# Prompt attention of a hybrid decoder layer: the compressed branch formed per unit inside the steps, the bias table loaded by slots

## The chip, the core and the metric

The kernel runs on one core of one Trainium2 chip. The metric is device time in microseconds (us) of one execution, lower is better. The kernel before took 3111.39 us, the median of three runs (3107.76 to 3112.82).

The core has five engines with a program each: TensorE (PE) multiplies matrices, with its weight loads shown apart (PEld); VectorE (DVE), ScalarE (ACT) and GpSimd (POOL) work element by element; SyncE (SP) issues the DMA transfers. They wait for each other by semaphores. Matmuls write to PSUM, eight banks of 512 float32 columns; `ps[:, k, ...]` in the code is bank k.

## What is computed

One inference step of one decoder layer, for a prompt of 512 tokens and a sample group of 8 sequences with 8 tokens each: norm, a joint input projection, sparse attention next to a state-space mixer, an output projection, and a gated feed-forward block. The change touches the attention of the prompt. It has 16 query heads of 64 elements in 4 KV groups, and each head adds three branches: compressed keys (31 blocks of 32 tokens), selected blocks, and a window. All three take their bias from one table by the distance of query and key.

```python
def nsa_block(q, gate, q_pos, kc, vc, c_end, imp_map, k_sel, v_sel, kw, vw, kw_pos, rel_table):
    dist_c = q_pos[:, None] - c_end[None, :]
    bias_c = table[rel_bucket(dist_c)].transpose(0, 2, 3, 1)[None]
    s_c = jnp.einsum('btgrd,bngd->btgrn', q, kc).astype(jnp.float32) * SCALE + bias_c
    p_c = masked_softmax(s_c, (dist_c >= 0)[None, :, None, None, :])
    o_c = jnp.einsum('btgrn,bngd->btgrd', p_c.astype(vc.dtype), vc).astype(jnp.float32)
    ...
    s_s = jnp.einsum('btgrd,btgksd->btgrks', q, ks).astype(jnp.float32) * SCALE + bias_s
    ...
    s_w = jnp.einsum('btgrd,bkgd->btgrk', q, kw).astype(jnp.float32) * SCALE + bias_w
    ...
    o = (gate[:, :, 0, :, :, None] * o_c + gate[:, :, 1, :, :, None] * o_s
         + gate[:, :, 2, :, :, None] * o_w)
```

Of 512 prompt tokens there are 8 blocks of 64, and the 8 best are selected, so for the prompt the selected branch is plain causal attention over its own keys.

## The kernel before

Each engine's program is written out by hand, in the order in which it runs; nothing reorders it. The layer is cut into phases. The phases that matter here are, in order of time: the loads for the sample group's compressed blocks, the sample attention, the prompt attention, the output projection. At `join` all engines wait for the end of a phase.

**The bias rows.** PE forms `bias_rows` in SBUF, 16 partitions (one per head) of 656 elements. SP stores it with one DMA, L544, sixteen times over, to DRAM (`bias_scratch`, `rb` in the code). In SP's queue that DMA stands among the loads of cached rows for the sample group (`cmp_rows`, L564, eight DMAs for each of nine rounds `k`, the first being the prompt's): it is issued at the head of round 3 (of 0 to 8), when `bias_rows_ready` is set. At the head of round 7 SP waits until it has landed (`rb_stored`) and reads the sample group's small tables back, 16 DMAs each at L550 and L551. During the last rounds of the sample attention SP reads the prompt's bias table, `bias_p` (`TT` in the code): 128 partitions, 16 heads, 512 elements, row p shifted by p, in 32 DMAs of 128 KB (L581). A slot is four heads and takes eight of them, one for each 16 partitions; the slots go in the order 1, 2, 3, 0.

**The prompt attention.** A unit U is a pair of heads, `8*(U//4) + U%4` and that plus 4, of two KV groups; there are 8 units. A step S is one block of 128 queries of one unit, so there are 4 steps (i = 0 to 3) in a unit and 32 in all; step i has 128*(i+1) keys. A step has four parts x: two heads, first for the selected and then for the window branch, in PSUM banks 0 to 3. The loops of the engines run over S, each engine some steps behind another:

- PE: `p_scores(S)` (L2204, K^T by q), `p_transposes(S-2)` (probabilities, L2217, and the compressed ones of that step, L2224), `p_values(S-3)` (L2238, and L2242 for the compressed ones). An f32 matmul leaves two records in the trace. Before the loop there are eight matmuls of 512 columns that nobody reads, and three before S = 1 and before S = 2 (`keep_busy`, L1751).
- DVE: `scores_min(S)` (add the bias, row minimum, L1459), then `probs_normed(S-1)` (sums, reciprocals, and the scaling by gates for two of the four parts, L1467 to L1472). In every fourth step it copies the unit's result out of PSUM (L749).
- ACT: the exponentials of step S (L975), between them the copies of the transposed probabilities of S-2 from PSUM (L986, L989).
- POOL: the scaling of the other two parts (L1703).

**The compressed branch** is done for all 16 heads ahead of the loop. PE forms 64 matmuls of 31 columns (L2191) into four banks when K^T is in SBUF (`kp_evac`). DVE waits for the whole of `bias_p` (`ld_TT` at 512, that is 32 DMAs), fills a tensor `bias_c` (`cmb`) with the mask value (L1429), copies the bias of the 31 block ends into it (L1433, four copies), then for four groups of heads adds it to the scores, takes the minimum, clamps it and subtracts (L1438 to L1441, `C_sub`). ACT takes the exponentials (L970). DVE's `compressed_probs`, after the minima of step 0, forms sums and reciprocals and scales (L1446 to L1450, `C_p`). PE waits for all four `C_sub` before its first `p_scores`, and for all four `C_p` before the first compressed transposes.

```python
            join(dve, 4)
            dve.wait_ge(ld_TT, 512)
            dve.memset(cmb[:], MASKED).then_inc(v_ready, 1)
            ...
            keep_busy(4, 8)
            pe.wait_ge(C_sub, 4)
            for S in range(NSTEP + 3):
                if 1 <= S <= 2:
                    keep_busy(5, 3)
```

Of the kernel before, what the change touches and what calls it, by code (L numbers as in the profile page):

```python
# [34 lines left out]
NCMP = 31  # L35
# [65 lines left out]
def build(nc, A, O):  # L101
    ctx = ExitStack()
    with ctx:
# [170 lines left out]
        rb = nc.dram_tensor("bias_scratch", (NH, 16, BL), F32).ap()  # L274
        gsc = nc.dram_tensor("gate_scratch", (128, 24), F32).ap()
# [63 lines left out]
        cmb = at("bias_c", [128, NH, 4, NCMP], RA + 32768)  # L339
# [3 lines left out]
        cm = at("cmp_softmax_small", [128, NH, 4], RX + 7680)  # L343
        KTp = at("K_T_prompt", [128, 2, 2, 512], XF)
        scp = [at(f"scores_p{i}", [128, 4, 512], RA + 49152 + 8192 * i if i < 2 else XF + 11520) for i in range(3)]
        ld_TT, kp_mm, kp_evac = sem("ld_TT"), sem("kp_mm"), sem("kp_evac")
        P_mm, P_min, P_exp, P_p, P_T, P_Te, P_pv, P_o = [sem("pa_" + x) for x in ("scores", "min", "exp", "probs", "pT_mm", "pT_evac", "pv", "o_evac")]
        C_mm, C_sub, C_exp, C_p = [sem("pa_c_" + x) for x in ("scores", "shifted", "exp", "probs")]
# [63 lines left out]
        def _(sp):  # L412
# [128 lines left out]
            for k, s in enumerate(CORD):  # L541
                if k == 3:
                    sp.wait_ge(rb_ready, 1)
                    sp.dma_start(rb, brow[:].unsqueeze(1).broadcast_to([NH, 16, BL])).then_inc(rb_stored, 16)  # L544
                if k == 7:
                    sp.wait_ge(rb_stored, 16)
                    sp.wait_ge(gsc_stored, 16 * 3 * NB)
                    sp.wait_ge(cmp_set, 2)
                    for h in range(NH):
                        sp.dma_start(sb_[8 * h:8 * h + 8, 0, :], dram(rb, h * 16 * BL + 8, [[BL - 1, 8], [1, 512]])).then_inc(ld_b, 16)  # L550
                        sp.dma_start(nb[8 * h:8 * h + 8, 56:64], dram(rb, h * 16 * BL + BX, [[BL - 1, 8], [1, 8]])).then_inc(ld_b, 16)  # L551
                    sp.dma_start(gsm_[:], gsc).then_inc(ld_b, 16)
# [200 lines left out]
        def _(act):  # L753
# [379 lines left out]
        def _(dve):  # L1133
# [293 lines left out]
            dve.wait_ge(ld_TT, 512)  # L1427

            dve.memset(cmb[:], MASKED).then_inc(v_ready, 1)  # L1429
            dve.wait_ge(v_ready, 3)  # L1430
            for i in range(4):
                n = 7 + 8 * i
                last = dve.tensor_copy(cmb[:, :, i, 0:n], TT[:, :, 415 - 128 * i:512:16])  # L1433
            ch(last)
            for b in range(4):
                B = slice(4 * b, 4 * b + 4)
                dve.wait_ge(C_mm, b + 1)
                ch(dve.tensor_tensor(pcp[:, B], ps[:, b, 0:496].rearrange("p (h i n) -> p h i n", h=4, i=4), cmb[:, B], ALU.add))  # L1438
                ch(dve.tensor_reduce(cm[:, B], pcp[:, B], AX.X, ALU.min))
                ch(dve.tensor_scalar(cm[:, B], cm[:, B], CLAMP, None, ALU.min))  # L1440
                dve.tensor_tensor(pcp[:, B], pcp[:, B], bc(cm[:, B], [128, 4, 4, NCMP]), ALU.subtract).then_inc(C_sub, 1)  # L1441
            def compressed_probs():
                for b in range(4):
                    B = slice(4 * b, 4 * b + 4)
                    dve.wait_ge(C_exp, b + 1)
                    ch(dve.tensor_reduce(cm[:, B], pcp[:, B], AX.X, ALU.add))  # L1446
                    ch(dve.tensor_scalar(cm[:, B], cm[:, B], TINY, None, ALU.max))
                    ch(dve.reciprocal(cm[:, B], cm[:, B]))
                    ch(dve.tensor_tensor(cm[:, B], cm[:, B], gdt[:, 0:4, B].rearrange("p i h -> p h i"), ALU.mult))
# [996 lines left out]
```

## Time and profile before

| | before |
|---|---|
| median of the runs | 3111.39 us |
| profiled execution | 3113.56 us |
| its span, first to last instruction | 3111.8 us |
| mean granted clock of TensorE | 0.981 |
| PE busy | 2992.3 us (96%) |
| PEld busy | 2796.7 us (90%) |
| DVE busy | 1101.2 us (35%) |
| ACT busy | 1012.9 us (33%) |
| POOL busy | 1122.0 us (36%) |
| HBM read and written, over the span | 94 GB/s |

Busy time is an average over all phases. What one phase is limited by has to be read in that phase: in the timeline of its engines, with the idle time ahead of an instruction and what ended it, and in the chain of work that ended last, which is followed back from the end of the program through whatever released each step. The granted clock is 1.0 at 2.4 GHz and 0.5 at 1.2 GHz.

### The profile page before, as it was taken

To read this page: it belongs to the slowest core of one execution; us is meant where nothing else is said; L and a number is where in the kernel's file an instruction comes from. 1 tells how busy PE (TensorE), PEld (TensorE's weight loads), DVE (VectorE), ACT (ScalarE), POOL (GpSimd) and SP (SyncE) were. 2 spreads that over 40 slices of the span, in tenths; PEclk is the share of its full clock that TensorE was granted. 3 is DMA by queue.
4 is the path that set the end of the run, shared out by engine and by line. 5 is a ranking of instruction groups with operands and counts; after the bars stand their busy time and mean duration, and the time that the engine had idled before them with its cause. 6 is when DMAs were issued, how large, how long until landed. Compare 5 with 4: busy or idle time off the path is not lost.

```text
span 3111.8 us, 57668 instructions
## 1 busy us (share of the span) xinstructions
PE 2992.3 (96%) x22398; PEld 2796.7 (90%) x22398; DVE 1101.2 (35%) x1885; ACT 1012.9 (33%) x1979; POOL 1122.0 (36%) x910
## 2 busy tenths in 40 slices
PE   8999999988987889998999999999999999999998
PEld 7999977776955658997999999999999999999998
DVE  3155330027435553126222222222222233434444
ACT  4222322244343663226222222222222223434433
POOL 2444323343010223335434434434434443344333
PEclk9999999998998899998999999999999999999999
DMA  6333343331555004433222222222222222222234
GB/s 189 84 81 81 85 129 91 92 90 39 108 177 109 1 2 135 152 107 106 81 82 83 81 81 84 81 82 84 81 81 84 81 81 81 83 83 81 81 109 143
DMA packets 385851, 285.39 MB, mean 92 GB/s; under 512 B 95603, under 2 KB 322003, under 8 KB 384396
## 3 DMA queue, kind: packets, MB, share of 16 engines
q1 hardware_dynamic: 383620, 279.04, 31.8%
q10 hardware_dynamic: 2112, 4.72, 0.4%
q8 instruction: 80, 1.31, 0.2%
q14 instruction: 39, 0.32, 0.0%
HBM read 259.98 MB, written 31.97 MB: 94 GB/s over the span
## 4 chain that ended last, share of the span: by engine, by line
PE 85%; ACT 4%; DVE 4%; issue 3%; SPq 3%; POOL 1%; DMA 0%; POOLq 0%; DVEq 0%; ACTq 0%; PEldq 0%
PE ps L2375 17%; PE ps L1770 15%; PE ps L1772 15%; PE ps L1771 14%; PE ps L2273 7%; PE ps L1830 3%; PE ps L1831 3%; PE ps L1832 3%; SPq L564 2%; PE ps L2238 1%; PE ps L2204 1%; ACT scores_p L975 1%; ACT pT_prompt L986 1%; PE ps L2128 1%; PE ps L2217 1%
## 5 line engine op out<-in xcount | busy, mean ns | idle before, releaser
L1712 POOL TENSOR_TENSOR w_lo<-w_raw,w_hi 128x512 fp32r<-128x512 f32 x572 | 740.3, 1294 | 1108.1 <-ACT w_hi L1080 626.6
L1770 PE MATMUL ps<-hT_hi,w_hi 128*128 128x288 f32 x3520 | 1048.7, 298 | 1.0 <-DVE hT_lo L1143 0.6
L1771 PE MATMUL ps<-hT_lo,w_hi 128*128 128x288 f32 x3520 | 1041.5, 296 | 0.0
L1772 PE MATMUL ps<-hT_hi,w_lo 128*128 128x288 f32 x3520 | 1037.8, 295 | 0.0
L1772 PEld LDWEIGHTS ps<-hT_hi,w_lo 128*128 128x128 f32 x3520 | 665.9, 189 | 0.0
L1770 PEld LDWEIGHTS ps<-hT_hi,w_hi 128*128 128x128 f32 x3520 | 662.4, 188 | 3.0 <-DVE hT_lo L1143 0.8
L1771 PEld LDWEIGHTS ps<-hT_lo,w_hi 128*128 128x128 f32 x3520 | 664.0, 189 | 0.0
L1080 ACT ACTIVATE w_hi<-w_raw 128x512 fp32r<-128x512 f32 x328 | 208.3, 635 | 813.9 <-PE ps L1772 813.9
L1645 POOL TENSOR_TENSOR w_lo<-w_raw,w_hi 128x512 fp32r<-128x512 f32 x176 | 233.1, 1324 | 416.9 <-ACT w_hi L760 416.9
L760 ACT ACTIVATE w_hi<-w_raw 128x512 fp32r<-128x512 f32 x258 | 162.9, 631 | 611.1 <-PE ps L1772 229.6
L743 DVE TENSOR_TENSOR act_lo<-ffn_act_T,act_hi 128x576 fp32r<-128x576 f32 x172 | 218.2, 1269 | 320.0 <-ACT act_hi L736 319.9
L2375 PE MATMUL ps<-act_hi,w_hi 128*128 128x288 f32 x1376 | 294.9, 296 | 1.8 <-DVE ffn_out_T L1593 1.2
L2375 PE MATMUL ps<-act_hi,w_lo 128*128 128x288 f32 x1376 | 294.8, 296 | 0.0
L2375 PE MATMUL ps<-act_lo,w_hi 128*128 128x288 f32 x1376 | 294.5, 296 | 0.0
L2375 PEld LDWEIGHTS ps<-act_hi,w_hi 128*128 128x128 f32 x1376 | 221.7, 189 | 2.6 <-issue 2.6
L2375 PEld LDWEIGHTS ps<-act_lo,w_hi 128*128 128x128 f32 x1376 | 221.8, 189 | 0.0
L2375 PEld LDWEIGHTS ps<-act_hi,w_lo 128*128 128x128 f32 x1376 | 221.7, 189 | 0.0
L734 ACT ACTIVATE w_hi<-w_raw 128x512 fp32r<-128x512 f32 x172 | 109.0, 634 | 338.2 <-PE ps L2375 334.2
L1830 PE MATMUL ps<-w_hi,hT_hi 128*128 128x512 f32 (+1 forms) x400 | 159.2, 398 | 0.7 <-ACT zs L687 0.7
L1560 DVE TENSOR_TENSOR ffn_xr<-ps,rs_rows_sb 128x288 f32<-128x288 f32 x43 | 19.7, 459 | 393.4 <-PE ps L1772 393.4
L1831 PE MATMUL ps<-w_hi,hT_lo 128*128 128x512 f32 (+1 forms) x400 | 156.5, 391 | 0.0
L1832 PE MATMUL ps<-w_lo,hT_hi 128*128 128x512 f32 (+1 forms) x400 | 155.6, 389 | 0.0
(385 smaller groups left out, 3615.3 us busy)
## 6 DMA issues: line engine op xcount, KB each, us to landing
w_raw<-in_ffn_w_gate SPq DMA_DIRECT2D x172, 256.0 KB, 2.9
w_raw<-in_ffn_w_up SPq DMA_DIRECT2D x172, 256.0 KB, 2.9
w_raw<-in_ffn_w_down SPq DMA_DIRECT2D x172, 256.0 KB, 3.0
w_raw<-in_w_in SPq DMA_DIRECT2D x144, 256.0 KB, 2.8
w_raw<-in_w_out SPq DMA_DIRECT2D x64, 256.0 KB, 3.2
w_raw<-in_w_in SPq DMA_DIRECT2D x64, 128.0 KB, 2.8
cmp_rows<-in_cache_kv SPq DMA_DIRECT2D x64, 128.0 KB, 3.1
kv_rows<-in_cache_kv SPq DMA_DIRECT2D x32, 256.0 KB
```

The lines of the kernel that those rows point to most:

```text
L743: dve.tensor_tensor(a_lo[:, v % 2, :], src, a_hi[:, v % 2, :].bitcast(F32), ALU.subtract).then_inc(alo_done, 1)
L1080: act.activation(w_hi[:, j % 2, :], w_raw[:, (U_FFN + j) % 4, :], ACT.Copy).then_inc(hi_done, 1)
L1645: pool.tensor_tensor(w_lo[:, j % 2, :], w_raw[:, j, :], w_hi[:, j % 2, :].bitcast(F32), ALU.subtract).then_inc(lo_done, 1)
L1712: pool.tensor_tensor(w_lo[:, u % 2, :], w_raw[:, u % 4, :], w_hi[:, u % 2, :].bitcast(F32), ALU.subtract).then_inc(lo_done, 1)
L1770: pe.matmul(o, W[0], X[0], start=(k == 0), stop=False)
L1771: pe.matmul(o, W[0], X[1], start=False, stop=False)
L1772: i = pe.matmul(o, W[1], X[0], start=False, stop=(k == KT - 1))
L1830: pe.matmul(o, X[0], W[0], start=(k == 0), stop=False)
L1831: pe.matmul(o, X[1], W[0], start=False, stop=False)
L1832: i = pe.matmul(o, X[0], W[1], start=False, stop=last_)
L2273: m = pe.matmul(ps[:, 2 * f + h, 0:HALF], W[wt], mix[:, k, HALF * h:HALF * h + HALF], start=(k == 0 and x == 0), stop=False, skip_group_ch ...
L2375: m = pe.matmul(ps[:, 2 * f + h, 0:HALF], W[wt], act_[:, v % 2, HALF * h:HALF * h + HALF], start=(k == 0 and x == 0), stop=False, skip_gro ...
```

## The change

The rows are stored by four DMAs of four heads each, so that a slot of the table holds the heads of two units that follow each other (`rb_row`, `head_at`), and the loads of each slot count on a semaphore of their own. DVE waits only for the slot that the unit uses. `bias_c`, the 64 matmuls ahead of the loop and DVE's and ACT's work on them go away, and with them PE's eight unread matmuls and its wait for `C_sub`. In their place each unit forms its own compressed branch: PE puts eight matmuls into free columns of banks 0 and 1 ahead of the scores of the unit's first step; DVE adds the bias straight from `bias_p` in four small adds among that step's minima (`c_scores`), and takes minimum, clamp and difference at the end of that iteration (`c_shift`); ACT takes one exponential for the two heads; DVE forms the probabilities in the second step (`c_probs`). PE waits for the adds (`C_read`) ahead of the scores of the second step. The masked elements come from one fill of `probs_c_prompt` by POOL at the phase's start.

```diff
+        def rb_row(h):
+            return 8 * (h // 8) + 2 * (h % 4) + h // 4 % 2
...
-        cmb = at("bias_c", [128, NH, 4, NCMP], RA + 32768)
...
+        TT_SLOT = (1, 2, 0, 3)
+        TT_ROWS = {1: 192, 2: 192, 3: 192, 0: 256}
+        def head_at(U, par):
+            return 4 * TT_SLOT[U // 2] + 2 * (U % 2) + par
...
-                    sp.dma_start(rb, brow[:].unsqueeze(1).broadcast_to([NH, 16, BL])).then_inc(rb_stored, 16)
+                    for h in range(0, NH, 4):
+                        sp.dma_start(dram(rb, 16 * rb_row(h) * BL, [[32 * BL, 4], [BL, 16], [1, BL]]),
+                                     brow[h:h + 4, :].unsqueeze(1).broadcast_to([4, 16, BL])).then_inc(rb_stored, 16)
                 if k == 7:
-                    sp.wait_ge(rb_stored, 16)
+                    sp.wait_ge(rb_stored, 64)
...
-                                 dram(rb, 64 * j * BL + 136 - 16 * a, [[BL - 1, 16], [16 * BL, 4], [1, 512]])).then_inc(ld_TT, 16)
+                                 dram(rb, 64 * TT_SLOT.index(j) * BL + 136 - 16 * a, [[BL - 1, 16], [16 * BL, 4], [1, 512]])).then_inc(a_loaded[j], 16)
...
-            for b in range(4):
-                act.wait_ge(C_sub, b + 1)
-                act.activation(pcp[:, 4 * b:4 * b + 4], pcp[:, 4 * b:4 * b + 4], ACT.Exp, scale=-1.0).then_inc(C_exp, 1)
...
+                if S < NSTEP and S % 4 == 0:
+                    U = S // 4
+                    act.wait_ge(C_sub, U + 1)
+                    act.activation(pcp[:, 2 * U:2 * U + 2], pcp[:, 2 * U:2 * U + 2], ACT.Exp, scale=-1.0).then_inc(C_exp, 1)
...
-            dve.wait_ge(ld_TT, 512)
-            dve.memset(cmb[:], MASKED).then_inc(v_ready, 1)
...
+            def c_scores(U):
+                dve.wait_ge(v_ready, 3)
+                h = head_at(U, 0)
+                for i in range(4):
+                    n = 7 + 8 * i
+                    last = dve.tensor_tensor(pcp[:, 2 * U:2 * U + 2, i, 0:n], ps[:, 0:2, 128 + NCMP * i:128 + NCMP * i + n],
+                                             TT[:, h:h + 2, 415 - 128 * i:512:16], ALU.add)
+                last.then_inc(C_read, 1)
+            def c_shift(U):
+                B = slice(2 * U, 2 * U + 2)
+                dve.wait_ge(C_read, U + 1)
...
             def scores_min(S):
...
+                if S % 8 == 0:
+                    j = TT_SLOT[U // 2]
+                    dve.wait_ge(a_loaded[j], TT_ROWS[j] + 128)
                 for x in range(4):
+                    if x == 2 and i == 0:
+                        c_scores(U)
...
-                if S == 0:
-                    compressed_probs()
                 if 1 <= S <= NSTEP:
                     probs_normed(S - 1)
+                if S < NSTEP and S % 4 == 0:
+                    c_shift(S // 4)
+                if S < NSTEP and S % 4 == 1:
+                    c_probs(S // 4)
...
+            pool.memset(pcp[:], MASKED).then_inc(v_ready, 1)
...
             def p_scores(S):
                 U, i, heads = step(S)
                 n = 128 * (i + 1)
+                if i == 1:
+                    pe.wait_ge(C_read, U + 1)
                 for x in range(4):
...
+                    if i == 0 and x == 0:
+                        for i2 in range(4):
+                            for par in range(2):
+                                hc, qc = heads[par], 64 * par
+                                pe.matmul(ps[:, par, 128 + NCMP * i2:128 + NCMP * i2 + NCMP],
...
-                if S == 0:
-                    pe.wait_ge(C_p, 4)
+                if i == 0:
+                    pe.wait_ge(C_p, U + 1)
...
-            keep_busy(4, 8)
-            pe.wait_ge(C_sub, 4)
```

How this moves the rows of three engines. SP, in the middle of its loads for the sample group, before:

```order
L564 DMA cmp_rows<-in_cache_kv 64x8x64
L544 DMA bias_scratch<-bias_rows 256x1x656 [waits bias_rows_ready]
L564 ISA
L564 DMA cmp_rows<-in_cache_kv 64x8x64
L564 ISA
L564 DMA cmp_rows<-in_cache_kv 64x8x64
```

and after:

```order
L576 DMA cmp_rows<-in_cache_kv 64x8x64
L555 DMA bias_scratch<-bias_rows 4x16x656 [waits bias_rows_ready]
L555 DMA bias_scratch<-bias_rows 4x16x656 x3
L576 ISA
L576 DMA cmp_rows<-in_cache_kv 64x8x64
L576 ISA
L576 DMA cmp_rows<-in_cache_kv 64x8x64
```

One DMA out of 16 partitions has become four out of 4 partitions each, in the same place, ahead of the loads of round 3.

PE, from the moment K^T is in SBUF to the scores of step 2, before (`con` holds the identity; L1751 are the unread matmuls):

```order
L2191 MATMUL ps<-k_cmp_T,qT 128x31 [waits kp_evac]
L2191 MATMUL ps<-k_cmp_T,qT 128x31 x63
L1751 MATMUL ps<-con 128x512 x8
L2204 MATMUL ps<-K_T_prompt,qT 128x128 [waits pa_c_shifted]
L2204 MATMUL ps<-K_T_prompt,qT 128x128 x3
L1751 MATMUL ps<-con 128x512 x3
L2204 MATMUL ps<-K_T_prompt,qT 128x256 [waits pa_min]
L2204 MATMUL ps<-K_T_prompt,qT 128x256
L2204 MATMUL ps<-K_T_prompt,qT 128x256 [waits pa_min]
L2204 MATMUL ps<-K_T_prompt,qT 128x256
L1751 MATMUL ps<-con 128x512 x3
L2204 MATMUL ps<-K_T_prompt,qT 128x384 [waits pa_min]
```

and after:

```order
L2224 MATMUL ps<-k_cmp_T,qT 128x31 [waits kp_evac]
L2224 MATMUL ps<-k_cmp_T,qT 128x31 x7
L2227 MATMUL ps<-K_T_prompt,qT 128x128 x4
L1775 MATMUL ps<-con 128x512 x3
L2227 MATMUL ps<-K_T_prompt,qT 128x256 [waits pa_min,pa_c_scores_read]
L2227 MATMUL ps<-K_T_prompt,qT 128x256
L2227 MATMUL ps<-K_T_prompt,qT 128x256 [waits pa_min]
L2227 MATMUL ps<-K_T_prompt,qT 128x256
L1775 MATMUL ps<-con 128x512 x3
L2227 MATMUL ps<-K_T_prompt,qT 128x384 [waits pa_min]
```

Fifty-six compressed matmuls, eight unread ones and the wait for DVE stand no longer ahead of the first scores; the scores of step 1 have a second wait, for the adds.

DVE, from the end of the sample attention on, before (the last row is the first minimum of step 0; three more groups like the one of L1438 to L1441 stand ahead of it):

```order
L1415 COPY mix_attn<-ps 64x8x8
L1429 MEMSET bias_c 128x1984 [waits ld_TT,phase_done]
L1433 COPY bias_c<-bias_p 128x16x7 [waits softplus_arg]
L1433 COPY bias_c<-bias_p 128x16x15
L1433 COPY bias_c<-bias_p 128x16x23
L1433 COPY bias_c<-bias_p 128x16x31
L1438 TENSOR_TENSOR probs_c_prompt<-ps,bias_c 128x496 [waits pa_c_scores,dve_chain]
L1439 TENSOR_REDUCE cmp_softmax_small<-probs_c_prompt 128x16 [waits dve_chain]
L1440 TENSOR_SCALAR cmp_softmax_small<-cmp_softmax_small 128x16 [waits dve_chain]
L1441 TENSOR_TENSOR probs_c_prompt<-probs_c_prompt,cmp_softmax_small 128x496 [waits dve_chain]
```

and after, with step 0 (`kv_rows_loaded1` counts the loads of slot 1; `softplus_arg` is the name of `v_ready`, which POOL's fill sets):

```order
L1480 ISA scores_p_130,softmax_small<-ps,bias_p 128x128 [waits pa_scores,kv_rows_loaded1,phase_done]
L1480 ISA softmax_small 128x1
L1480 ISA scores_p_130,softmax_small<-ps,bias_p 128x128 [waits pa_scores]
L1480 ISA softmax_small 128x1
L1446 TENSOR_TENSOR probs_c_prompt<-ps,bias_p 128x2x7 [waits softplus_arg]
L1446 TENSOR_TENSOR probs_c_prompt<-ps,bias_p 128x2x15
L1446 TENSOR_TENSOR probs_c_prompt<-ps,bias_p 128x2x23
L1446 TENSOR_TENSOR probs_c_prompt<-ps,bias_p 128x2x31
L1480 ISA scores_p_130,softmax_small<-ps,bias_p 128x128 [waits pa_scores]
L1480 ISA softmax_small 128x1
```

The minima of step 0 now come first, and four adds for one pair of heads stand between the second and the third of them; the same pattern stands at the first step of every unit.

## Rows read from the trace of the kernel before

**Rows 1.** Timeline, start of prompt attention: start, us, engine, line, operation, tiles [idle before <-releaser].

```profile
966.76 11.83 PE L2191 MATMUL ps<-k_cmp_T,qT 64*128 64x31 f32 x128 [0.69 <-ACT K_T_prompt L967]
...
978.62 1.71 DVE L1429 MEMSET bias_c<- 128x1984 f32 x1 [16.01 <-DMA bias_p<-bias_scratch]
...
990.82 0.71 PE L2204 MATMUL ps<-K_T_prompt,qT 64*128 64x128 f32 x8 [3.11 <-DVE probs_c_prompt L1441]
...
991.46 2.84 PE L1751 MATMUL ps<-con 128*128 128x512 f32 x6
...
994.23 1.13 PE L2204 MATMUL ps<-K_T_prompt,qT 64*128 64x256 f32 x8
...
1000.21 0.42 DVE L1459 CUSTOM_DVE_ANT_0 scores_p<-ps,bias_p 128x256 f32<-128x256 f32 x1
...
1002.52 0.55 DVE L1459 CUSTOM_DVE_ANT_0 scores_p<-ps,bias_p 128x384 f32<-128x384 f32 x1
...
1002.57 1.00 PE L2217 MATMUL ps<-con,scores_p 128*128 128x128 f32 x4
```

**Rows 2.** Timeline, the start of one unit in the running loop.

```profile
1032.41 0.87 PE L2217 MATMUL ps<-con,scores_p 128*128 128x128 f32 x6
...
1033.88 0.46 ACT L986 ACTIVATE pT_prompt<-ps 128x384 f32<-128x384 f32 x1
...
1034.40 0.55 PE L2217 MATMUL ps<-con,scores_p 128*128 128x128 f32 x3 [1.12 <-ACT pT_prompt L986]
...
1038.36 0.42 DVE L1459 CUSTOM_DVE_ANT_0 scores_p<-ps,bias_p 128x256 f32<-128x256 f32 x1 [2.00 <-PE ps L2204]
...
1039.39 0.60 ACT L986 ACTIVATE pT_prompt<-ps 128x512 f32<-128x512 f32 x1 [2.13 <-PE ps L2217]
...
1045.10 0.56 DVE L1459 CUSTOM_DVE_ANT_0 scores_p<-ps,bias_p 128x384 f32<-128x384 f32 x1 [4.28 <-PE ps L2204]
```

**Rows 3.** Chain that ended last (start us, us, what): values at three unit starts.

```profile
1036.31 1.02 PE ps L2238 x16
...
1057.81 1.91 PE ps L2238 x16
...
1081.89 1.91 PE ps L2238 x16
```

**Rows 4.** The same chain over the sample group's loads.

```profile
782.67 0.66 SPq L544
...
784.33 4.51 SPq L564
789.02 1.10 SPq L564
...
814.21 0.46 SPq L550
...
825.72 0.61 SPq L564
...
838.41 2.87 DMA cmp_rows<-in_cache_kv
```

**Rows 5.** Timeline, SP queue, the loads of the bias table.

```profile
947.47 20.66 SPq L581 DMA_DIRECT2D bias_p<-bias_scratch  x32
```

**Rows 6.** Window on L2191: stretch, us, PE busy, PEld busy, PEclk, DMA share, GB/s.

```profile
967.70:968.70 1.00, 1.00 (x24) 1.00 (x22) 1.00 1.15 154
```

**Rows 7.** DVE's groups by form, prompt attention: busy us, mean ns | idle before.

```profile
L1439 DVE TENSOR_REDUCE cmp_softmax_small<-probs_c_prompt 128x16 f32<-128x496 f32 x4 | 2.7, 670 | 0.1
...
L1447 DVE TENSOR_SCALAR cmp_softmax_small<-cmp_softmax_small 128x16 f32<-128x16 f32 x4 | 0.7, 174 | 0.1
```

**Rows 8.** DMA issues: tensors, queue, count, KB each, us to landing.

```profile
bias_scratch<-bias_rows SPq DMA_DIRECT2D x1, 656.0 KB, 8.7
```

**Rows 9.** Windows during the store and the output weights: DVE, PEclk, DMA share, GB/s.

```profile
786.00:787.00 1.00, 0.00 (x0) 1.00 0.90 97
978.00:979.00 1.00, 0.00 (x0) 0.50 1.05 391
```

More of the change, by code:

```diff
@@ L343, in build @@
         cm = at("cmp_softmax_small", [128, NH, 4], RX + 7680)
+        TT_SLOT = (1, 2, 0, 3)
+        TT_ROWS = {1: 192, 2: 192, 3: 192, 0: 256}
+        def head_at(U, par):
+            return 4 * TT_SLOT[U // 2] + 2 * (U % 2) + par
         KTp = at("K_T_prompt", [128, 2, 2, 512], XF)
         scp = [at(f"scores_p{i}", [128, 4, 512], RA + 49152 + 8192 * i if i < 2 else XF + 11520) for i in range(3)]
-        ld_TT, kp_mm, kp_evac = sem("ld_TT"), sem("kp_mm"), sem("kp_evac")
+        kp_mm, kp_evac = sem("kp_mm"), sem("kp_evac")
         P_mm, P_min, P_exp, P_p, P_T, P_Te, P_pv, P_o = [sem("pa_" + x) for x in ("scores", "min", "exp", "probs", "pT_mm", "pT_evac", "pv", "o_evac")]
-        C_mm, C_sub, C_exp, C_p = [sem("pa_c_" + x) for x in ("scores", "shifted", "exp", "probs")]
+        C_read, C_sub, C_exp, C_p = [sem("pa_c_" + x) for x in ("scores_read", "shifted", "exp", "probs")]
         P_r, P_q = sem("pa_sum_inverses"), sem("pa_window_probs")
@@ L1425, in _ @@
             join(dve, 4)
-            dve.wait_ge(ld_TT, 512)
-            dve.memset(cmb[:], MASKED).then_inc(v_ready, 1)
[L1430 to L1438, printed above, removed]
+            def c_scores(U):
[6 more added lines that the diff above has]
+                last.then_inc(C_read, 1)
@@ L1439, in _ @@
+            def c_shift(U):
+                B = slice(2 * U, 2 * U + 2)
+                dve.wait_ge(C_read, U + 1)
                 ch(dve.tensor_reduce(cm[:, B], pcp[:, B], AX.X, ALU.min))
                 ch(dve.tensor_scalar(cm[:, B], cm[:, B], CLAMP, None, ALU.min))
[L1441 to L1449, printed above, removed]
-                    dve.tensor_tensor(pcp[:, B], pcp[:, B], bc(cm[:, B], [128, 4, 4, NCMP]), ALU.mult).then_inc(C_p, 1)
+                dve.tensor_tensor(pcp[:, B], pcp[:, B], bc(cm[:, B], [128, 2, 4, NCMP]), ALU.subtract).then_inc(C_sub, 1)
@@ new lines, in c_probs @@
+            def c_probs(U):
+                B, h = slice(2 * U, 2 * U + 2), 8 * (U // 4) + U % 4
+                dve.wait_ge(C_exp, U + 1)
+                ch(dve.tensor_reduce(cm[:, B], pcp[:, B], AX.X, ALU.add))
+                ch(dve.tensor_scalar(cm[:, B], cm[:, B], TINY, None, ALU.max))
+                ch(dve.reciprocal(cm[:, B], cm[:, B]))
+                ch(dve.tensor_tensor(cm[:, B], cm[:, B], gdt[:, 0:4, h:h + 5:4].rearrange("p i h -> p h i"), ALU.mult))
+                dve.tensor_tensor(pcp[:, B], pcp[:, B], bc(cm[:, B], [128, 2, 4, NCMP]), ALU.mult).then_inc(C_p, 1)
@@ L2185, in _ @@
             pe.wait_ge(kp_evac, 4)
-            for x in range(8):
-                for i in range(4):
-                    for par in range(2):
-                        h = 8 * (x // 4) + 4 * par + x % 4
-                        g, q = h // 4, 64 * par
-                        ins = pe.matmul(ps[:, h // 4, 124 * (h % 4) + NCMP * i:124 * (h % 4) + NCMP * i + NCMP],
-                                        qT[q:q + 64, 4 * (g // 2) + h % 4, 128 * i:128 * i + 128], kcT[q:q + 64, 8, g // 2, :], start=True, stop=True)
-                        if h % 4 == 3 and i == 3:
-                            ins.then_inc(C_mm, 1)
             def p_scores(S):
```

10 lines of the change are left out of this document (6 added, 4 removed).

## The prediction, made before the changed kernel had run

> **What bounds the kernel now.** I read the table of engine shares first: TensorE (PE) is busy nearly everywhere, so a gain has to come from a stretch where PE works for nobody or waits. Then the timeline between the sample attention and the first prompt scores [rows 1]. The reader should see three things there. PE runs the 64 compressed matmuls (128 records) from 966.76 for 11.83 us, but nobody reads them until VectorE (DVE) starts, and DVE stands still for 16.01 us on the DMA of the bias table and starts at 978.62. From then until 990.82, when the first window scores start, DVE alone is on the path (fill, four copies, four groups of add, minimum, clamp, subtract). After the first scores it works until 1000.21 on the compressed probabilities, and the minima of step 1 wait for that, though PE began their scores at 994.23. So some 33 us lie between 966.76, when K_T is ready, and a running step loop. Then I read one steady unit of the loop for the idle time that new work can use [rows 2], the starts of three units [rows 3], and last the SP queue, because the change also rewrites one of its stores: there the chain is SP issuing loads one after the other, and PE goes on when the last of them has landed [rows 4].
>
> The profiled execution took 3113.56 us (span 3111.8), 2.17 above the median of 3111.39; I make the sum on the first and take 2.2 off at the end.
>
> **The change, part by part.**
>
> *The start of the loop.* The wait for the whole table goes; step 0 now waits for eight loads, the first of the 32 issued from 947.47 on [rows 5]. All 32 have landed when DVE starts at 978.62, so a quarter takes some 8 us and lands near 956, before K_T is ready; the second quarter is due two units later. PE then runs 8 compressed matmuls, 16 records. At full clock, which is granted just there, 24 records start in a microsecond [rows 6], so 0.7 us. First scores at 967.5 instead of 990.82: 23.3 us. Of what followed before, the two groups of warm-up matmuls stay: 0.64 us after the first scores the first group begins, and the scores of step 1 come 2.77 us later (991.46 to 994.23); the second group the same [rows 1]. So step 1 scores at 970.9, step 2 at 970.9 + 1.1 + 2.8 = 974.8, and the first transposes after these (1.5 us) at 976.3, against 1002.57. On DVE: step 1 minima from 971.4 to 972.8, step 0 normalised by 973.8, the compressed probabilities of unit 0 (1.6 us, below) by 975.4, where the minima of step 2 begin; before, 1002.52. That is 26.3 by PE and 27.1 by DVE. I take **-26.7 us**. At half clock the two warm-up groups would cost 2.8 more each, so -21 is the weaker end.
>
> *The pieces inside the steps.* Per unit PE gets 0.7 us, before the first-step scores. Queued behind it are those scores and the transposes of two steps before, six records at 1032.41 in the unit I read. ScalarE (ACT) takes the first three of them at 1033.88, after exponentials that it has to finish first; three transposes take 0.55 us, so some 0.9 us are free, and PE then waits 1.12 us [rows 2]. DVE gets four small adds (14 to 62 elements), a minimum, a clamp and a subtract in the first step, and five operations in the second. A minimum over 496 elements takes 0.670 us, a clamp of 16 takes 0.174 [rows 7]; so 248 elements cost about 0.41, and a small add or clamp near 0.18. First step 0.75 + 0.41 + 0.18 + 0.41, with gaps 1.85 us; second step two of 0.41 and three of 0.2, with gaps 1.6. DVE idles 2.00 us between these two steps and 4.28 after the second [rows 2]. The four adds stand ahead of two minima and of the previous step's normalisation, for which GpSimd (POOL) and then PE's transposes wait; those 0.75 us are part of the same 2.00. ACT gets one exponential of 248 elements, about 0.41, where it idles 2.13. PE's new wait, for the four adds, is over before its turn. I take **0**; if nothing hid them, all pieces of a unit are 0.7 + 1.85 + 0.41 + 1.6 = 4.6 us, 36 for eight. POOL's fill of 1984 elements begins when the sample attention ends, some 6 us before DVE's first add; DVE needs 1.71 us for the same fill [rows 1], so POOL may be three times slower.
>
> *The clock.* Units come in two lengths: 1036.31 to 1057.81 is 21.5 us, 1057.81 to 1081.89 is 24.1, and at the start of the long one the same 16 records take 1.91 instead of 1.02 us [rows 3], which is half clock, after a stage in which PE waited for ACT. The change puts 0.7 us of PE work into that stage, and it moves all units in time. I can't say which units will fall: **0**, with two of them either way, 5 us.
>
> *The store of the bias rows.* This part has the disputed price. One DMA from 16 partitions becomes four DMAs of 4 partitions each, in the middle of the SP queue. Before, the store (656 KB, 8.7 us to landing) brought the rate down to some 100 GB/s with the DMA engines 90% busy, while the loads of output weights into 128 partitions reach 391 [rows 8, 9]: a transfer between few partitions is slow here. Behind it SP was held: store and first load took from 782.67 to 784.33, 0.85 more than a load alone, the second load took 4.51 us to issue instead of 0.61, the third 1.10 [rows 4]. SP lost 0.85 + 3.9 + 0.5 = 5.2 us, and SP is the path: its last load lands at 841.3 and PE works only then [rows 4]. Lower bound: four quarters cost what the whole did, plus three issues of some 0.35: +1.0. Upper bound: the rate goes with the partitions, a quarter of 100 GB/s, and the four follow one another: 26 us instead of 6.5, and SP is held in proportion, four times 5.2 less 5.2: +15.7. The nearest row is the store itself, which shows both a rate far below that of wide loads and the hold: I take the upper bound, **+15.7**.
>
> The Trainium skill, *SBUF — State Buffer*, section "Door 1: The DMA port swizzle", gives 104 GB/s for partitions 0 to 15 and 27.6 for 0 to 3. By it the four stores take 24 us (an estimate), and the term would be +14; the row's 100 GB/s agree with its first figure, and no row shows the second.
>
> Sum: 3113.56 - 26.7 + 0 + 15.7 = 3102.6; less 2.2, **3100.4**.
>
> **Rivals.**
> - *The stores hold only their own loads, not SP.* If SP can queue past the slow stores, the loads behind them land some 18 us late, but from 814.21 to 825.72 SP issues small loads while none of these is due [rows 4]; most of the delay is absorbed there. Then the term is +1.0: 3087.9, less 2.2, 3085.7. Against it: the hold of 4.51 us right behind the store. The skill's *DMA: Bandwidth & Descriptors*, section "Why a DMA increments its semaphore by 16 and not by 1", speaks for it in part: a DMA whose slowest dimension is 4 uses 4 of the 16 engines, which leaves twelve free. No row shows such a DMA of any size.
> - *The pieces are not hidden (slower).* Place: DVE at a unit's first step. If the adds and the shift push the next minima, and ACT's exponential the transposes behind it, the unit pays 1.85 + 0.41 = 2.3 us, 18 for eight: 3102.6 + 18 - 2.2 = 3118.4. With the store at its upper bound the kernel is slower than before from 1.4 us per unit on (11.0 / 8). Against it: 2.00 and 2.13 us of idle time in just that place.
> - *The loop does not start early.* If the first eight loads land only with the others near 978, the scores start at 978.5 or later and the gain shrinks by 11: 3111.4. Against it: they are issued first, 14 us ahead of the last eight or more.
>
> **How the numbers follow.** The forecast 0.58; SP not held 0.31; pieces not hidden 0.07; no early start 0.04. The forecast's own range is 3094 to 3108 (a hold of 10 to 21 us, clock either way). The range has to reach the first rival: 3083 to 3108. A measurement of this kernel tells some 0.2% (6.2 us) from no change, so faster means below 3105.2. Five in six of the forecast's cases and all of the first rival's lie there: 0.79. Within 0.2%: the rest of the forecast and the last rival, 0.13. Slower: 0.08.
>
> **What would show it.** First window scores within 1 us of the end of K_T's evacuation, and the first transposes some 9 us later. Units of 21.5 or 24.1 us as before, with DVE's idle time before the minima of steps 1 and 2 shrunk but not gone. In the SP queue, four stores and a load behind them that takes 15 us or more to issue; the sample attention begins 10 to 20 us later than before. If instead the loads behind the stores issue in 0.6 us each, the first rival is right. The forecast is wrong altogether if PE waits for DVE in the first two steps of each unit.

## The result, and the profile after

The changed kernel takes 3089.80 us (median of four runs, 3088.42 to 3091.44) beside 3112.11 for the kernel before; the ratio is 0.993, 95% interval 0.991 to 0.995. Measured again (experiment 11) it was 3090.80 beside 3110.88, ratio 0.9929 (0.9902 to 0.9956). The forecast was 3100.4 with a range of 3083 to 3108 and faster the likeliest sign: sign and range held, but 22.3 us were gained where 11.0 were forecast (from the 3111.39 known then), and two terms of the sum were off by 3 and 9 us.

The start of the prompt attention after, in the timeline, beside [rows 1]:

```profile
977.18 1.08 PE L2224 MATMUL ps<-k_cmp_T,qT 64*128 64x31 f32 x16 [0.69 <-ACT K_T_prompt L979]
978.10 0.69 PE L2227 MATMUL ps<-K_T_prompt,qT 64*128 64x128 f32 x8
...
978.72 2.84 PE L1775 MATMUL ps<-con 128*128 128x512 f32 x6
978.74 0.29 DVE L1480 CUSTOM_DVE_ANT_0 scores_p<-ps,bias_p 128x128 f32<-128x128 f32 x1 [5.73 <-PE ps L2227]
...
981.50 1.13 PE L2227 MATMUL ps<-K_T_prompt,qT 64*128 64x256 f32 x8
...
986.82 0.66 PE L2240 MATMUL ps<-con,scores_p 128*128 128x128 f32 x4
```

The 16 compressed records are followed at once by the first scores, VectorE takes them 0.64 us later, and PE transposes 8.72 us after the first scores (11.75 before). The queue of SP, in its timeline, beside the store in [rows 4]:

```profile
780.90 7.51 SPq L555 DMA_DIRECT2D bias_scratch<-bias_rows  x4
788.60 36.12 SPq L576 DMA_DIRECT2D cmp_rows<-in_cache_kv  x32
824.83 0.45 SPq L562 DMA_DIRECT2D bias_s<-bias_scratch  x1
...
957.87 20.54 SPq L593 DMA_DIRECT2D bias_p<-bias_scratch  x32
```

and the same in the chain that ended last (start, us, what):

```profile
781.46 0.32 SPq L555
781.82 2.92 SPq L555
784.78 3.63 SPq L555
788.60 3.90 SPq L576
792.68 3.14 SPq L576
...
802.96 0.60 SPq L576
```

The third and fourth store and five loads behind them take 1.8 to 3.9 us each to issue, where a load alone takes 0.60. What the core's DMA moved meanwhile, in a window as in [rows 9] (busy time of a tile that does not run there, granted clock, DMA share, GB/s):

```profile
784.00:792.00 8.00, 0.00 (x0) 1.00 0.24 30
```

A quarter of the DMA engines is busy and 30 GB/s move, where the store before kept 0.90 of them busy at 97. Last the loop. In the timeline of PE the values of each unit's first step stand once per unit, eight times in all; of the kernel before the first and the last of them, and of the changed kernel the first two and the last:

```profile
1013.17 1.79 PE L2238 MATMUL ps<-pT_prompt,kvt 128*64 128x128 f32 x16
...
1173.81 1.98 PE L2238 MATMUL ps<-pT_prompt,kvt 128*64 128x128 f32 x16
```

```profile
997.10 1.09 PE L2261 MATMUL ps<-pT_prompt,kvt 128*64 128x128 f32 x16
...
1018.63 1.09 PE L2261 MATMUL ps<-pT_prompt,kvt 128*64 128x128 f32 x16
...
1149.06 1.61 PE L2261 MATMUL ps<-pT_prompt,kvt 128*64 128x128 f32 x16
```

Seven units take 160.64 us before and 151.96 after. The granted clock tells them apart (window, PE busy, granted clock, DMA share, GB/s), in a long unit of the kernel before and then at the same place of a unit after:

```profile
1058.00:1060.00 2.00, 2.00 (x20) 0.50 0.00 0
```

```profile
1018.00:1020.00 2.00, 1.79 (x23) 1.00 0.00 0
```

Laid end to end, the two profiled executions differ as follows (spans 3111.8 and 3087.1, difference -24.7):

| stretch | before | after | difference |
|---|---|---|---|
| program start to first store | 782.67 | 780.90 | -1.8 |
| first store to SP's first small table | 31.54 | 43.93 | +12.4 |
| from there to the first load of the bias table | 133.26 | 133.04 | -0.2 |
| from there to the first scores | 43.35 | 20.23 | -23.1 |
| first scores to first transposes | 11.75 | 8.72 | -3.0 |
| from there to the first unit's values | 10.60 | 10.28 | -0.3 |
| seven units | 160.64 | 151.96 | -8.7 |
| rest | 1938.0 | 1938.0 | 0.0 |

The first line belongs to work that the change does not touch.

### The profile page after: what moved, and what is told of

Same layout as the page of the kernel before. It is cut to its first block, busy times and chain, and to the rows that moved or that the text cites. A ratio compares the mean times of both kernels' runs of the same rounds, so it can differ in the third digit from the quotient of the medians.

```text
span 3087.1 us, 57712 instructions
## 1 busy us (share of the span) xinstructions
PE 2969.0 (96%) x22382; PEld 2781.3 (90%) x22382; DVE 1106.0 (36%) x1940; ACT 1013.9 (33%) x1983; POOL 1124.0 (36%) x911
## 4 chain that ended last, share of the span: by engine, by line
PE 87%; ACT 4%; issue 3%; DVE 3%; SPq 2%; POOL 1%; DMA 0%; DVEq 0%; POOLq 0%; ACTq 0%; PEldq 0%
PE ps L2396 17%; PE ps L1794 15%; PE ps L1796 15%; PE ps L1795 15%; PE ps L2294 7%; PE ps L1854 3%; PE ps L1855 3%; PE ps L1856 3%; SPq L576 1%; PE ps L2261 1%; ACT scores_p L984 1%; PE ps L2227 1%; ACT pT_prompt L995 1%; PE ps L2240 1%; PE ps L2152 1%
```

## Experiments

Three questions were open: whether the four stores are what delays SP, and through what; why the units became shorter; and what loading by slots is worth by itself. Each kernel is the one named with one edit. Where times of several chips stand side by side, the ratio to the kernel before on the same chip is given.

**1. The split store alone, in the kernel before.**

```diff
-sp.dma_start(rb, brow[:].unsqueeze(1).broadcast_to([NH, 16, BL])).then_inc(rb_stored, 16)
+for h in range(0, NH, 4):
+    sp.dma_start(dram(rb, 16 * h * BL, [[16 * BL, 4], [BL, 16], [1, BL]]),
+                 brow[h:h + 4, :].unsqueeze(1).broadcast_to([4, 16, BL])).then_inc(rb_stored, 16)
...
```

> The kernel before with the store of the bias rows alone split into four DMAs of four partitions, heads in their old order. Theory (these stores run on a quarter of the DMA engines: after the change the DMA share was 0.23 to 0.26 at 25 to 33 GB/s, before 0.91 at 100; SP is held behind them): from the first store to SP's first load of the small tables 44 us instead of 31.5, DMA share near 0.25, time 12 us above the kernel before, some 3124. Rival (the later start of the sample attention came from something else in the change): 31.5 to 33 us, at most 1 us above before.

Measured: 3121.99 beside 3112.97, ratio 1.0025 (1.0013 to 1.0038). The local stretch, in SP's timeline, is 43.31 us:

```profile
782.51 9.35 SPq L545 DMA_DIRECT2D bias_scratch<-bias_rows  x4
...
825.82 0.45 SPq L552 DMA_DIRECT2D bias_s<-bias_scratch  x1
```

and the window in the middle of the stores reads as after the change:

```profile
786.00:792.00 6.00, 0.00 (x0) 1.00 0.25 33
```

So the stores alone bring the whole local delay, +11.8 us, and the rival that something else delayed the sample attention falls. The median rose by 9 rather than 12. In the profiled run the loop was shorter than in the kernel before, though its code is the same: six units, from the first unit's values to the seventh's, took 132.38 us (1025.71 to 1158.09) where they took 139.01, because fewer of them fell to half clock.

**2. One store of 16 partitions, in the changed kernel.** GpSimd copies the small table of weights into the new order of heads, so that the rows come out of the matmul in that order.

```diff
-for h in range(0, NH, 4):
...
+sp.dma_start(rb, brow[:].unsqueeze(1).broadcast_to([NH, 16, BL])).then_inc(rb_stored, 16)
...
+pool.tensor_copy(tabp.rearrange("p (a c b) -> p a c b", a=2, b=2), tab.rearrange("p (a b c) -> p a c b", a=2, b=2)).then_inc(tab_ready, 1)
...
```

> The changed kernel, with the order of the rows made by GpSimd (it copies the 33x16 table of weights into the new order of heads before the matmul), so that one DMA stores all 16 partitions again. Theory (partitions or engines of the four stores cost the time): the stretch from store to small tables is back at 31.5 us, the median is 12 lower than the changed kernel's 3089.8, some 3078. Rival (the stores are not what delayed the sample attention): 3090. All units of the loop stay at 21.5 us if these are kept at full clock by the added matmuls; if the place in time decides on the clock, some of them come back at 24.

Measured: 3082.92 in the median, but four runs from 3076.17 to 3090.01, ratio 0.9892 (0.9865 to 0.9919). The profiled run is the one of 3090.01, and its local stretch is 41.62 us, against the theory. The window shows another cause than a slow store:

```profile
784.00:786.00 2.00, 0.00 (x0) 0.50 0.94 101
```

The store runs at 101 GB/s as in the kernel before, but TensorE's granted clock is 0.50, and it stays there to some 803. In this stage PE transposes the rows that SP loads, four buffers deep, and SP now waits for PE, once and for 9.7 us (waits of the SP queue: us in total, times, longest):

```profile
SPq L576 <- PE ps L2040: 9.7, 1, 9.7
```

Less that wait the stretch is 31.9 us, as in the kernel before; in the changed kernel SP has no such wait. The next two kernels test the store without it; the clock is taken up in experiments 8, 10 and 12.

**3. Four stores, each of all 16 partitions and a quarter of the copies.** The rows are formed as in experiment 2.

```diff
-for h in range(0, NH, 4):
...
+for c in range(0, 16, 4):
+    sp.dma_start(dram(rb, c * BL, [[16 * BL, NH], [BL, 4], [1, BL]]),
+                 brow[:].unsqueeze(1).broadcast_to([NH, 4, BL])).then_inc(rb_stored, 16)
...
```

> As the kernel with one store, but with four DMAs, each of all 16 partitions and four of the 16 copies. If what costs is that each DMA reaches 4 partitions: like one store, plus some 1 us for three more issues, 3079. If what costs is the number of DMAs: like the changed kernel, 3090, with 44 us from store to small tables.

Measured: 3079.46 in the median, ratio 0.9900 (0.9869 to 0.9932). Local stretch 32.01 us:

```profile
781.36 3.88 SPq L557 DMA_DIRECT2D bias_scratch<-bias_rows  x4
...
813.37 0.45 SPq L564 DMA_DIRECT2D bias_s<-bias_scratch  x1
```

The number of DMAs costs nothing that shows here; four stores hold SP as little as one. What costs is that each of them reached four partitions.

**4. Four stores out of four partitions each, 8 apart.** PE forms the rows on 128 partitions, eight equal ones for a head.

```diff
-brow = at("bias_rows", [NH, BL], RX + 5376)
+brow = at("bias_rows", [128, BL], RX + 5376)
...
 for h in range(0, NH, 4):
...
+    sp.dma_start(dram(rb, 16 * h * BL, [[16 * BL, 4], [BL, 16], [1, BL]]),
+                 brow[8 * h:8 * h + 32:8, :].unsqueeze(1).broadcast_to([4, 16, BL])).then_inc(rb_stored, 16)
...
```

> The changed kernel with the bias rows formed on 128 partitions, 8 equal ones for each head, and the four DMAs each out of 4 partitions that lie 8 apart, with 16 copies. If the rate of a store is limited by the port that 4 neighbouring partitions share: the DMA share stays near 0.25 but the rate rises to some 100 GB/s, and the time falls to some 3079. If it is limited by the four DMA engines that such a DMA uses: 25 to 33 GB/s at a share of 0.25 as in the changed kernel, 44 us from store to small tables, 3090.

Measured: 3081.85 in the median, ratio 0.9906 (0.9877 to 0.9936), local stretch 31.57 us. The window in the middle of its stores:

```profile
786.00:788.00 2.00, 0.00 (x0) 1.00 0.26 93
```

Still a quarter of the DMA engines, as in the changed kernel, but 93 GB/s instead of 30. This is the run that separates two explanations which agree in the changed kernel's trace: the number of engines is not the limit of the changed kernel's stores, the place of the four partitions is. The pattern in DRAM is that of experiment 1, which moved 33 GB/s, so the source decides; whether the 93 are the limit of four engines or of the four places, this run can't tell. The Trainium skill, *SBUF — State Buffer*, section "Door 1: The DMA port swizzle", says that four neighbouring partitions share a port and that partitions 0, 8, 16 and 24 lie on four; the trace agrees, 30 GB/s by one group of four neighbours (the page says 27.6), 93 by four ports, 97 by the 16 partitions before, which lie on four ports too. The Trainium skill's rule on engines in *DMA: Bandwidth & Descriptors*, section "Why a DMA increments its semaphore by 16 and not by 1", by which a DMA whose slowest dimension is 4 uses four of the 16, fits too (shares of 0.24 and 0.26), but it does not set the time of the changed kernel's stores.

**5. One store out of 128 partitions**, two copies each, rows as in experiment 4.

```diff
-for h in range(0, NH, 4):
...
+sp.dma_start(dram(rb, 0, [[2 * BL, 128], [BL, 2], [1, BL]]), brow[:].unsqueeze(1).broadcast_to([128, 2, BL])).then_inc(rb_stored, 16)
...
```

> The changed kernel with the bias rows formed on 128 partitions, 8 equal ones for each head, and stored by one DMA in which every partition writes two copies. If the ports that the source partitions share set the rate and with it the hold of SP: the store lands in 2 to 4 us (8.7 in the kernel before), the loads behind it issue in 0.6 us each, and the stretch from store to small tables is 27 us, 4.5 less than in the kernel before and 17 less than after the change; 3073 on a quiet run. If SP is held by the store whatever its width: 31.5 us, 3078.

Measured: 3074.53 in the median, ratio 0.9897 (0.9847 to 0.9947); three of four runs lie between 3073.29 and 3074.75, one at 3096.56. The store lands in 4.0 us (8.7 in [rows 8]), in the list of DMA issues, and in a window behind its issue the core's DMA, loads included, moves up to 412 GB/s:

```profile
bias_scratch<-bias_rows SPq DMA_DIRECT2D x1, 656.0 KB, 4.0
```

```profile
784.00:785.00 1.00, 0.00 (x0) 1.00 1.08 412
```

The local stretch is 27.96 us, 16 below the changed kernel and 3.6 below the kernel before. Part of the hold was there all along, and it goes away when the source is wide.

**6. The kernel before, with eight unread matmuls ahead of each unit's first scores.**

```diff
+                    if i == 0 and x == 0:
+                        for i2 in range(4):
+                            for par in range(2):
+                                ...
+                                pe.matmul(ps[:, par, 128 + NCMP * i2:128 + NCMP * i2 + NCMP],
...
```

> The kernel before with one addition: ahead of the scores of each unit's first step PE forms eight matmuls of 31 columns that nobody reads, the ones that the change puts there. Theory (the changed kernel's units are short because PE waits for ScalarE 0.9 us less at that place and keeps its full clock): every unit takes 21.5 us, where before four of seven took 22.1 to 24.3; the seven together 152 instead of 160.6, the kernel some 5 to 9 us faster, 3103 to 3107 beside 3112. Rival (the units are short for another reason: order of the vector work, or the place in time): units of 24 us stay, 3112.

Measured: 3107.01 beside 3110.25, ratio 0.9981 (0.9961 to 1.0001): by the median not told from no change, since runs of the kernel before lie between 3103 and 3126 here. The trace is clear. Its timeline has the seven units at 21.5 to 22.1 us, and PE waits 0.25 us where it waited 1.12 in [rows 2]:

```profile
1035.14 0.55 PE L2224 MATMUL ps<-con,scores_p 128*128 128x128 f32 x3 [0.25 <-ACT pT_prompt L986]
...
1037.00 1.09 PE L2245 MATMUL ps<-pT_prompt,kvt 128*64 128x128 f32 x16
...
1058.53 1.09 PE L2245 MATMUL ps<-pT_prompt,kvt 128*64 128x128 f32 x16
```

Six units take 129.72 us, where the kernel before takes 139.01 over the same six (160.64 less the last, 21.63).

**7. The changed kernel, compressed matmuls in the first unit only.** The kernel leaves out the compressed scores of the other seven units, so its output is not the layer's.

```diff
-                    if i == 0 and x == 0:
+                    if S == 0 and x == 0:
```

> The changed kernel with the eight compressed matmuls in the first unit only; the other seven units add the bias to whatever stands in those columns, so their compressed branch is not computed. All else stays, VectorE's and ScalarE's pieces too. Theory: PE waits for ScalarE again some 1.1 us at each unit's start, and several units fall to half clock for a while and take 24 us; 5 to 9 us slower than the changed kernel, 3095 to 3099. Rival: all units stay at 21.5, 3090.

Measured: 3095.28 in the median (3090.42 to 3102.63), ratio 0.9949 (0.9926 to 0.9971); the interval overlaps the changed kernel's, so the medians alone don't settle it. The timeline has the wait and the long units back:

```profile
1019.81 0.55 PE L2240 MATMUL ps<-con,scores_p 128*128 128x128 f32 x3 [1.12 <-ACT pT_prompt L995]
...
1021.66 1.97 PE L2261 MATMUL ps<-pT_prompt,kvt 128*64 128x128 f32 x16
...
1045.81 1.97 PE L2261 MATMUL ps<-pT_prompt,kvt 128*64 128x128 f32 x16
```

Six units take 24.0, 24.2, 24.0, 21.5, 21.5 and 22.3 us, together 137.5 instead of 129.7. With experiment 6 this settles it from both sides: the eight matmuls, read or not, keep the units short, by filling a wait for ScalarE behind which the clock can fall. It does not fall each time: behind waits of 1.11 to 1.13 us it fell in three of five units of the kernel before, in one of five in experiment 1 and in three of six here; behind the 0.25 us that the matmuls leave, in none. The place in time does not decide: in all kernels with these matmuls the same six units take 129.7 us, with loops that begin anywhere from 964 to 993, and with the long wait some are long in each.

**8. The wide store, without the unread matmuls at steps 1 and 2.**

```diff
-                if 1 <= S <= 2:
-                    keep_busy(5, 3)
```

> As the kernel with the wide store, without the two groups of three unread matmuls ahead of steps 1 and 2. By the forecast's reading they stand on the path: scores of step 1 come 2.8 us sooner, and those of step 2 too unless VectorE's compressed pieces end later; 3 to 5.5 us faster than the wide store if the clock holds. Rival (they hold the clock up): the first unit runs partly at half clock, gives 2 to 3 us back, and the times are equal within 2 us.

Measured: 3073.66 in the median, ratio 0.9884 (0.9846 to 0.9922), beside 3074.53 for experiment 5: the same within the runs. In the traces the first transposes come 6.5 us after the first scores (964.25 to 970.73) instead of 8.7 (965.62 to 974.35). The matmuls do stand on the path. The window over the start of the loop (PE's busy time, granted clock, DMA share, GB/s), first without, then with them:

```profile
966.00:970.00 4.00, 3.73 (x14) 0.50 1.11 155
```

```profile
966.00:970.00 4.00, 4.00 (x20) 1.00 1.10 153
```

But here the clock was low before the matmuls were missed: it fell at 953.6, in the sample attention, where both kernels run the same code:

```profile
953.00:954.00 1.00, 0.39 (x16) 0.55 1.05 135
```

That taking the matmuls away costs the clock is shown by the kernel of experiment 12, which lacks them too and begins the loop at full clock. There it falls behind a wait of PE for VectorE, and the first transposes come 6.1 us after the first scores (963.84 to 969.93):

```profile
965.53 1.76 PE L2233 MATMUL ps<-K_T_prompt,qT 64*128 64x256 f32 x8 [1.00 <-DVE probs_c_prompt L1446]
```

```profile
964.00:965.00 1.00, 0.53 (x9) 1.00 1.06 145
966.00:967.00 1.00, 1.00 (x8) 0.50 1.03 137
```

So 2.2 to 2.6 us are left of the 3 to 5.5 expected.

**9. The changed kernel, waiting for the whole bias table.**

```diff
-                    dve.wait_ge(a_loaded[j], TT_ROWS[j] + 128)
+                    for j in (TT_SLOT if S == 0 else (j,)):
+                        dve.wait_ge(a_loaded[j], TT_ROWS[j] + 128)
```

> The changed kernel, but before the first minimum VectorE waits for all 32 loads of the bias table, as before, not for the eight of the first slot. In the changed kernel's trace the loads are issued from 957.87 and the transfers fill the queues until some 988, the first minimum starts at 978.74. Theory (loading by slots is worth a part of its own): first minimum some 9 to 11 us later behind the first scores, 9 to 11 us slower than the changed kernel. Rival (the table is in before the first scores anyway, and only the work taken out ahead of the loop counts): no difference.

Measured: 3100.62, ratio 0.9961 (0.9946 to 0.9976), 9.8 above the changed kernel on the same chip (experiment 11). In the timeline VectorE waits for the DMA, 8.5 us behind the first scores instead of 0.64:

```profile
981.72 0.69 PE L2228 MATMUL ps<-K_T_prompt,qT 64*128 64x128 f32 x8
990.20 0.29 DVE L1481 CUSTOM_DVE_ANT_0 scores_p<-ps,bias_p 128x128 f32<-128x128 f32 x1 [13.85 <-DMA bias_p<-bias_scratch]
```

Loading by slots is worth some 8 us at the first minimum, 9 at the first transposes (17.87 us behind the first scores, at 999.59, instead of 8.72) and 10 by the medians; the rest of the 26 at the start comes from the work taken out ahead of the loop.

**10. The kernel of experiment 8 once more, beside the changed kernel.**

> The changed kernel with the wide store and without the two groups of unread matmuls, again, beside the changed kernel on one chip: by the two local terms (16 us in the SP queue, 2.3 us at the first transposes) 14 to 18 us faster than the changed kernel, ratio to the kernel before 0.987 to 0.989.

Measured: 3079.21 in the median (3072.69 to 3087.14), ratio 0.9889 (0.9862 to 0.9915): 11.6 faster than the changed kernel, less than the 14 to 18 expected. The profiled run, one of the slower ones at 3082.05, shows a cause. The local stretch is 41.74 us, as in experiment 2, again at half clock, and SP waits for PE, for 14.6 us; ahead of it PE waited for a load:

```profile
770.25 1.06 PE L2042 MATMUL ps<-con,cmp_rows 128*128 128x128 f32 x8 [0.89 <-DMA cmp_rows<-out_kv_prompt]
...
776.00:790.00 14.00, 14.00 (x69) 0.50 0.81 202
```

```profile
SPq L576 <- PE ps L2042: 14.6, 1, 14.6
```

**11. The changed kernel again, on that chip.**

> The changed kernel once more, on the chip of the next two, to compare with: 22 us below the kernel before, units of 21.5 us, 44 us from store to small tables.

Measured: 3090.80 beside 3110.88; six units 129.74 us, local stretch 43.9 us. PE waited 1.10 us for the load in this run, and its clock fell too, to 0.57 over 772 to 776, but it was back at full before the first store (780.96), and the local stretch is that of the changed kernel. The same in experiment 7, with a wait of 0.99 us.

**12. That wait covered.** Seven instead of four unread matmuls (14 records) between PE's matmuls for the bias rows and its first transposes, on top of experiment 8.

```diff
-            keep_busy(6, 4)
+            keep_busy(6, 7)
             pe.wait_ge(rb_ready, 1)
```

> The kernel with the wide store and without warm-ups in the loop, with seven instead of four unread matmuls between PE's matmuls for the bias rows and its first transposes of the sample group's rows. In the profiles so far in which PE waited 0.89 to 1.22 us there, its clock was at half from some 772 to 790 or 803, and where the store is fast SP then waits for PE: 42 instead of 28 us from store to small tables; where PE waited up to 0.80 us, the clock stayed. Theory (that wait decides): no wait there, full clock, 28 us, and no runs 10 us above the rest: median 3072 to 3075, ratio to the kernel before 0.986 to 0.988. Rival (the half clock comes from something else): runs between 3072 and 3087 as with the kernel before this one, median near 3079.

Measured: 3071.20 (3070.15 to 3076.73), ratio 0.9862 (0.9836 to 0.9888), the lowest ratio here, though the intervals of experiments 5, 8 and 10 overlap it. PE goes from the unread matmuls to the rows without a wait, and the window reads full clock:

```profile
767.49 6.28 PE L1780 MATMUL ps<-con 128*128 128x512 f32 x14
773.61 1.04 PE L2042 MATMUL ps<-con,cmp_rows 128*128 128x128 f32 x8
```

```profile
776.00:790.00 14.00, 13.53 (x124) 1.00 0.82 198
```

The local stretch is 29.72 us, 1.8 more than in experiment 5. The five runs spread over 6.6 us, where the six of experiment 10 spread over 14.5, as the theory asks; five runs don't exclude that it was luck. The half clock until 790 or 803 that the expectation names stood in experiments 2 and 10 only; in experiments 7 and 11 it was over by 776.

## Why the prediction was right, point by point

*The start of the loop* was read right. Forecast -26.7; measured -23.1 to the first scores (forecast -23.3) and -3.0 more to the first transposes, in sum -26.1. The first slot was in when K^T was, and the two groups of warm-up matmuls set the distance to the second and third scores, as said; experiment 9 shows what the rival of no early start would have cost, some 10 us.

*The pieces inside the steps* cost nothing, as forecast: a unit at full clock takes 21.53 us after and 21.50 before. One unit shows where they went. In its timeline:

```profile
1016.78 0.55 PE L2240 MATMUL ps<-con,scores_p 128*128 128x128 f32 x3 [0.25 <-ACT pT_prompt L995]
...
1020.75 0.42 DVE L1480 CUSTOM_DVE_ANT_0 scores_p<-ps,bias_p 128x256 f32<-128x256 f32 x1 [0.43 <-PE ps L2227]
...
1021.78 0.60 ACT L995 ACTIVATE pT_prompt<-ps 128x512 f32<-128x512 f32 x1 [1.01 <-PE ps L2240]
```

PE's wait shrank from 1.12 to 0.25, VectorE's idle time from 2.00 to 0.43, ScalarE's from 2.13 to 1.01 [rows 2]: shrunk, not gone. Of VectorE's 2.00 little is left. The rival of pieces that are not hidden may have been nearer than its 0.07 said; no run tries larger pieces.

*The clock* is the step that failed. The forecast saw the long units, saw that they fall to half clock behind PE's wait for ScalarE, and saw that the change puts 0.7 us of work into that wait; it then took 0 with 5 either way, as if which units fall were chance. It measured -8.7. The step missed that the same 0.9 us which made the matmuls free also took away most of the wait that went ahead of each fall (experiments 6 and 7), so that a gain was likelier than a loss. Its size is in part chance: the six units that take 129.7 us with the matmuls took 139.0 in the kernel before and 132.4 in experiment 1, with the same loop, a gain of 9.3 or of 2.7; the second lies within the 5 us that the forecast allowed.

*The store* was right in kind and in where it bites, and too dear: +12.4 locally against +15.7, inside the stated hold of 10 to 21. The upper bound let four quarters follow one another at a quarter of 100 GB/s, 26 us; the stores moved 30 to 33, so 656 KB take some 21. The rival that SP is not held is refuted by the 1.8 to 3.9 us of each issue. The hold was not in one load of 15 us or more, as the sign had it, but in two stores and five loads. Why an issue waits for what earlier DMAs move stays open. The reason given (few partitions) holds; experiment 4 narrows it to neighbouring ones.

So the total came out between the forecast and its first rival, not because SP was free but because the clock gave back 8.7 that the forecast had at nothing and the store cost 3.3 less than it said; 1.8 more came from the profiled execution of before being slower ahead of the store. That the range held is luck: 3089.8 lies outside the forecast's own 3094 to 3108, and the stated range covers it only because it was stretched to the first rival, which the trace refutes.

## What to carry to other kernels

When a piece of work is put into a wait of TensorE, look at what the clock did behind that wait: filling it can gain time beyond the work that it hides. A small tensor that is stored many times over should be formed on many partitions, since a store out of a few neighbouring ones is slow, and on a queue whose issues set the path everything behind it pays. When an edit makes one engine's stage fast, read again the engine it hands over to: in experiments 2 and 10, with a fast store, SP waited 9.7 and 14.6 us for PE at half clock, which the changed kernel's traces don't have. That the slow stores would have hidden such a wait is not shown.

## What the runs showed of the hardware that was not expected

The rate of a store by its source: 30 to 33 GB/s out of four neighbouring partitions, 93 out of four that lie 8 apart, 97 to 101 out of 16 neighbouring ones, up to 412 out of 128, each over a window and with what else moved in it; the share of busy DMA engines was 0.24 to 0.26 in both cases of four.

At the start of the sample group's rows the granted clock of TensorE fell in the profiles in which PE had waited for a load there for 0.89, 0.99, 1.10 and 1.22 us (experiments 10, 7, 11, 2), and did not in those with 0.58, 0.67, 0.79, 0.80 and 0.83 or without a wait. In two of the four (10 and 2) it stayed at half for 20 us and more, in the other two it was back within 4; what decides on that is open.

Equal waits don't bring equal clocks. Near the end of the sample attention PE waits 1.3 and then 0.6 us for VectorE in the kernels of experiments 5, 8, 10 and 12; in the profiles the clock fell there in experiments 8 (953.6) and 10 (967.7) and stayed at full in the other two.
